# Stick-breaking keys unpadded, with score matmuls on 64 rows

**Trace summary.** The page is one execution under the profiler, slowest core; times in us unless marked ns, Lnnn a source line. Parts: engine busy times, 40 slices in busy tenths (PEclk is TensorE's granted clock), DMA queues, the critical chain, the costliest instruction groups (busy, mean ns, idle before and its releaser), DMA issues.

```text
span 3403.3 us, 59473 instructions; the slowest of 8 cores (3383.1 to 3403.3 us)
## 1 busy us (share of the span) xinstructions
PE 2458.4 (72%) x14704; PEld 1198.4 (35%) x14704; DVE 1433.5 (42%) x3146; ACT 1988.0 (58%) x4420; POOL 859.7 (25%) x1477
## 2 busy tenths in 40 slices
PE   4876666566757878787758766665767478788987
PEld 2433333244423433333324333333444234333333
DVE  4432222222125575757444322223230255757474
ACT  3469999766644343434234799997667443434342
POOL 2013232323223131313210222223232231313131
PEclk9999989899978999999879999998988789999789
DMA  5100000000059574847341000000000694847463
GB/s 117 50 14 2 1 2 2 1 2 1 1 118 137 86 101 79 106 81 96 65 114 38 14 2 2 1 2 1 1 1 1 134 128 92 99 83 98 68 93 63
DMA packets 211381, 178.64 MB, mean 52 GB/s; under 512 B 6000, under 2 KB 187248, under 8 KB 211056
## 3 DMA queue, kind: packets, MB, share of 16 engines
q0 software_dynamic: 195072, 119.29, 27.6%
q1 hardware_dynamic: 15984, 55.53, 4.9%
HBM read 277.30 MB, written 16.78 MB: 86 GB/s over the span
## 4 chain that ended last, share of the span: by engine, by line
PE 37%; ACT 19%; issue 15%; DVE 14%; DMA 7%; POOL 5%; ACTq 1%; another core or an unknown queue 1%; DVEq 1%; POOLq 0%; SPq 0%
PE pb L629 10%; ACT arena L733 5%; DMA arena<-w_up 4%; ACT arena L775 4%; PE pb L618 4%; DVE arena L1014 4%; DVE arena L1013 4%; PE pb L499 4%; ACT arena L725 3%; PE pb L564 3%; PE pb L474 3%; PE pb L505 2%; ACT arena L810 2%; POOL arena L1070 2%; PE pb L605 2%
## 5 line engine op out<-in xcount | busy, mean ns | idle before, releaser
L618 PE MATMUL pb<-arena 128*128 128x512 bf16 x2816 | 661.3, 392 | 131.7 <-DMA arena<-w_up 123.9
L837 DVE TENSOR_TENSOR arena<-arena 128x512 bf16<-128x512 bf16 (+6 forms) x972 | 299.9, 325 | 727.8 <-PE pb L505 478.6
L499 PE MATMUL pb<-arena,cbf_sb 128*128 128x512 bf16 (+3 forms) x640 | 234.3, 366 | 314.4 <-POOL arena L1070 215.4
L618 PEld LDWEIGHTS pb<-arena 128*128 128x128 bf16 x2816 | 272.9, 100 | 518.2 <-issue 258.8
L775 ACT ACTIVATE arena<-pb 128x512 bf16<-128x512 f32 (+3 forms) x640 | 316.4, 532 | 113.3 <-PE pb L578 67.3
L733 ACT ACTIVATE arena<-arena 128x512 bf16<-128x512 f32 (+3 forms) x640 | 375.9, 587 | 0.0
L810 ACT ACTIVATE arena<-pb,cw_sb 128x512 f32<-128x512 f32 x352 | 266.9, 773 | 175.0 <-PE pb L618 166.8
L629 PE MATMUL pb<-arena 128*128 128x512 bf16 x1408 | 330.2, 399 | 52.2 <-POOL arena L1117 52.2
L740 ACT ACTIVATE arena<-pb 128x512 bf16<-128x512 f32 (+3 forms) x640 | 348.6, 545 | 26.9 <-PE pb L505 14.6
L725 ACT ACTIVATE arena<-pb 128x512 f32<-128x512 f32 (+3 forms) x640 | 351.4, 549 | 11.9 <-PE pb L491 10.0
L1111 POOL DMA_DIRECT2D arena<-w_up x176 | 164.6, 939 | 596.6 <-PE pb L618 589.5
(11 more groups left out here) (119 smaller groups left out, 3235.6 us busy)
## 6 DMA issues: line engine op xcount, KB each, us to landing
arena<-w_up POOLq DMA_DIRECT2D x176, 512.0 KB, 6.9
arena<-x SPq DMA_DIRECT2D x64, 512.0 KB, 4.3
out<-arena SPq DMA_DIRECT2D x32, 512.0 KB, 2.9
arena<-w_down POOLq DMA_DIRECT2D x22, 512.0 KB, 42.1
arena<-w_in POOLq DMA_DIRECT2D x16, 552.0 KB, 23.1
arena<-w_out POOLq DMA_DIRECT2D x16, 256.0 KB, 19.6
arena<-w_uq POOLq DMA_DIRECT2D x6, 192.0 KB, 5.2
arena<-g_mix SPq DMA_DIRECT2D x2, 512.0 KB, 5.4
```

Source lines behind the costliest of these rows:

```text
L499: ins = pe.matmul(p[:, 0:n], lhsT=ntri, rhs=spt[:, 0:n], start=False, stop=not two, skip_group_check=True)
L618: ins = pe.matmul(p[:], lhsT=wup[gg % 3][:, kc, part * 128:(part + 1) * 128], rhs=h2T[:, kc, :], start=(kc == 0), stop=(kc == 7))
L837: return dve.tensor_tensor(out=out, in0=a, in1=b_, op=op)
```

**Starting point.**

| what | value |
|---|---|
| time, median of 3 runs | 3504.63 us (3396.0, 3504.63, 3513.2) |
| span of the profiled execution, slowest core | 3403.3 us (cores 3383.1 to 3403.3; for this execution only the span is known) |
| TensorE / ScalarE / VectorE / GpSimd busy | 72% / 58% / 42% / 25% |
| mean granted TensorE clock, core 5 | 0.918 |
| projections, first batch entry | until 206 us |
| first score matmul to last score matmul, both entries | 205.9 to 2347.5 us |

**Computes.**

```python
# stick-breaking attention, per head; S = 2048, Dh = 64
z = jnp.einsum('bqhd,bkhd->bhqk', qb, kb) * Dh ** -0.5
log_beta = jax.nn.log_sigmoid(z)
log_keep = jnp.where(visible, jax.nn.log_sigmoid(-z), 0.0)
tail = lax.cumsum(log_keep, axis=3, reverse=True) - log_keep
a = jnp.where(visible, jnp.exp(log_beta + tail), 0.0)
out = jnp.einsum('bhqk,bkhd->bqhd', a.astype(v.dtype), vb)
```

**Change tried.** The keys are stored as the queries are: two heads in one tile of 128 rows. The memset of the padded tile and the waits on it are gone. Each key bank is evicted whole by one engine, ScalarE for even i and VectorE for odd i. The score matmul of head h takes rows 0 to 63 or 64 to 127 of keys and queries, by h being even or odd.

```diff
-                bk.use((b, "qk", T, i), 4 + qkv % 2, 1 if i < 4 else 2)
+                bk.use((b, "qk", T, i), 4 + qkv % 2)
...
-        KTz_flat = A1.take([128, 8 * S], BF16)
-        KTz = KTz_flat.rearrange("p (a b) -> p a b", a=8)
-        KT = KTz_flat[:, 0:4 * S].rearrange("p (a b) -> p a b", a=4)
+        KT = A1.take([128, 4, S], BF16)
...
-                        pe.matmul(p[:, 0:hi - lo], lhsT=KTz[:, h, kb * 128:(kb + 1) * 128], rhs=QT[:, h // 2, lo:hi], start=True, stop=True).then_inc(full[s0 % 4])
+                        pe.matmul(p[:, 0:hi - lo], lhsT=KT[(h % 2) * 64:(h % 2) * 64 + 64, h // 2, kb * 128:(kb + 1) * 128],
+                                  rhs=QT[(h % 2) * 64:(h % 2) * 64 + 64, h // 2, lo:hi], start=True, stop=True).then_inc(full[s0 % 4])
...
-                        elif i >= 4:
-                            act.wait_ge(d_ktz, b + 1)
-                            evac(key, KTz[0:64, 2 * (i - 4), T * 512:(T + 1) * 512], p[0:64, :])
+                        elif i >= 4 and i % 2 == 0:
+                            evac(key, KT[:, i - 4, T * 512:(T + 1) * 512], p[:])
...
-                        elif i >= 4:
-                            dve.wait_ge(d_ktz, b + 1)
-                            evac(key, KTz[64:128, 2 * (i - 4) + 1, T * 512:(T + 1) * 512], p[64:128, :])
+                        elif i >= 4 and i % 2 == 1:
+                            evac(key, KT[:, i - 4, T * 512:(T + 1) * 512], p[:])
...
-                pool.memset(KTz_flat, 0.0).then_inc(d_ktz)
```

More of the change, by code:

```diff
@@ L365, in build_program @@
         d_csq, d_cms, d_crms, d_krc = sem("d_csq"), sem("d_cms"), sem("d_crms"), sem("d_krc")
-        d_ktz, d_trig, d_trv, d_kro = sem("d_ktz"), sem("d_trig"), sem("d_trv"), sem("d_kro")
+        d_trig, d_trv, d_kro = sem("d_trig"), sem("d_trv"), sem("d_kro")
         d_sp, d_spm, d_lkz, d_lks, d_am, d_av = sem("d_sp"), sem("d_spm"), sem("d_lkz"), sem("d_lks"), sem("d_am"), sem("d_av")
```

**Estimate beforehand.** The prediction took ScalarE to set the pace in the stick-breaking stage. Its terms, 7 + 4 + 6 - 10 = 7 us faster, up to 17 us, led to 3490 us from the median of 3504.63 us, range 3372 to 3520 us.

**After the run.** Slower: a run takes 3.7% more time than it did.

The changed kernel took 3528.93 us (median of 4 runs, 3520.41 to 3574.35), the kernel before 3450.43 us (median of 4, 3396.0 to 3513.2). The ratio is 1.0366, with a 95% interval of 1.0338 to 1.0394: it is slower by 3.7%. The ratio leaves out runs in which one die was slowed (it compares 3396 us with 3520 to 3534 us), so it is not the quotient of the two medians.

What follows compares the result with a forecast made beforehand.

Steps and rivals of the forecast that it cites:

- the 17 us that it named as the most: Whole kernel: the gain if less is lost to the changes of rows, up to 17 us instead of 7 us.
- the score matmul keeps its columns, so its mean 370 ns should stay: Stick-breaking stage: with its columns unchanged, the score matmul on 64 rows should still take 370 ns on average.
- ScalarE sets the pace, most of TensorE's loss is hidden.: Stick-breaking stage: ScalarE idles only 6.3 and 13.1 us; TensorE mostly waits for the softplus, hiding most row-change loss.
- The changes of row count: Stick-breaking stage: TensorE loses time changing between 64 and 128 rows twice per piece; 10 us over both batches.
- The memset: Projection stage: without it the front chain starts about 12 us earlier; gain 7 us in first batch, 4 in second.
- The key evictions: Projection stage: one per bank instead of two saves about 0.7 us on the chain, eight times: 6 us.
- The way to the other side: Stick-breaking stage: drains and uncovered weight loads make TensorE set the tick; 96 us, 3590 us; slower by over 2%: 0.10.

**Why the prediction was wrong.**

**What was measured.** The change was forecast to leave the kernel about where it was (3490 us from 3504.63 us, 0.4% faster), and it is slower by 3.7% (1.0338 to 1.0394). The terms of the forecast add up to 7 us, which is 3498 us; 3490 us leans towards the 17 us that it named as the most. That the measured median, 3528.93 us, is only 39 us off is luck: the forecast started from a high one of times between 3396 and 3513 us. What the change does was missed by over 4%.

**The step that failed: "the score matmul keeps its columns, so its mean 370 ns should stay".** It went to 516 ns, and a 128-row matmul beside it, which the change does not touch, went from 367 to 515 ns. The mean granted clock of the stick-breaking stage fell from 0.94 to 0.56 (230 to 640 us, core 1), that is mostly to the level of 1.2 GHz. The lower clock is the main cause of the loss: this stage took 148 us more over both batch entries (895.5 to 1043.6 us on core 1), and all the rest got 20 us shorter. With padded keys and all else as before, the 64-row score matmul alone gave 1.0451 times the time of before; with unpadded keys and a score matmul on all 128 rows the kernel was at 0.9941. The forecast treated time per column as fixed, and asked of the 64 rows only what they do to their own matmul, not what they do to the clock of every matmul around them.

**Low clock, and not more work.** One more 128-row matmul in front of each 64-row one brought the clock to 1.00 and the kernel to 1.0024 of before, 3.3% under the changed kernel, although TensorE had one more matmul of the same columns to stream in each piece. A second 64-row matmul in that place left the clock at 0.57 on the same core (up to 0.72 on others of its die) and gave 1.0721. These two kernels differ in nothing but the rows of that matmul. With 96 rows, where no change of rows costs time, the clock was 0.84 and the stage 20 us longer than with 128 (922.0 against 901.7 us).

The Trainium skill, "TensorE: Matmul & The Clock Gate", Part 1, says that the default state is throttled and that activity releases it. This case agrees as to the two levels and the fall after the wait at the start of the stage. Its traces also show that busy time alone does not decide: the changed kernel stood at 0.50 with TensorE busy for 3.00 of 3.00 us, while the kernel before held 1.00 with 1.87 of 3.00 us.

**"ScalarE sets the pace, most of TensorE's loss is hidden."** ScalarE did set it at the full clock: before, it was idle for 6.3 and 13.1 us ahead of its two bank reads in 450 us. At the low clock, TensorE's order of work came through: 25.6 and 27.3 us of idle time in the same places. TensorE's slack was real but smaller than a halved clock takes. Nor was it the softplus alone that TensorE waited for, as the forecast had it: of 157.1 us of idle time ahead of the first tail matmul, 46.5 us ended with ScalarE's ln and 107.1 us with GpSimd's mask.

**The changes of row count, put at 10 us on the path.** At the full clock this held about: 0.1 us per change, two per piece, of which 15 us came through in the stage (934.7 against 919.3 us with and without changes, at the same clock). The size rests on one profile each. At the low clock, where the changed kernel was for most of the stage, a change took 0.13 us (0.53 us from start to start, against 0.41 us with 96 or 128 rows), and more of it came through: some 0.07 us per piece by a comparison of single pieces in the traces, an estimate, which is about a quarter of what a piece lost and about 40 us over 640 pieces. So 10 us was too small there; no run has the low clock all through the stage without the changes. The Trainium skill, "TensorEngine Tiling (Array Packing)", Key Properties, says that a change of tiling mode drains the engine. The start-to-start times, 0.31 to 0.32 us across a change and 0.22 us without, agree that a change costs time; the trace shows the weight load coming no earlier than the matmul there, and does not tell a drain from that.

**The memset, put at 11 us.** The reading was right: the memset had held the small cast, which went from 12.35 to 0.17 us. The size was too large. The first projection matmul starts 3.9 us earlier in the first entry (49.75 to 45.89 us), where it now waits 3.94 us for the weights, which land last. In the second entry it is 3.3 us, counted from the first weight load; what holds it there stays open.

**The key evictions, put at 6 us.** Too small. From the first projection matmul to the first score matmul it is 10.9 us less in each entry on core 5, and 8 us less by the medians of the eight cores (156 to 148 us). Before, each key bank needed both engines, and each engine had to come past its norm work first. In the first entry on core 5, TensorE's idle time in that stretch falls from 16.6 to 10.2 us, and the waits of the query and key matmuls (L474) for VectorE's evictions are gone (us in total, times, longest us):

```profile
PE pb L474 <- DVE arena L827: 6.2, 3, 2.1
```

The kernel before, core 5, in one chunk:

```profile
115.24 1.28 DVE L869 SCALAR_TENSOR_TENSOR arena<-arena,stat 128x1024 bf16<-128x1024 f32 x1 [0.17 <-DVE stat L866]
116.56 1.30 DVE L827 CAST arena<-pb 64x512 bf16<-64x512 f32 x2
...
117.40 0.81 PE L474 MATMUL pb<-arena 128*128 128x512 bf16 x3 [2.07 <-DVE arena L827]
```

TensorE stands still for 2.07 us until VectorE has done its half of a bank after the norm (L869). After, the same 32 matmuls run in one piece:

```profile
101.15 7.48 PE L472 MATMUL pb<-arena 128*128 128x512 bf16 x32
```

The forecast counted one eviction of 0.52 us on the chain and missed the wait of TensorE ahead of it, which stands in the same chain, as the eviction of 0.70 us at 116.56 us. The rest of the 10.9 us is TensorE's own busy time, 139.6 to 135.0 us, at a mean clock of 0.97 before and 0.99 after. Together the two gains were forecast at 17 us, and the kernel with all rows and unpadded keys was 20 us faster.

**The way to the other side, TensorE setting the tick, 3590 us.** The side was the right one, and TensorE's waits did reach ScalarE, but by the clock. The changes of rows, named as the reason, were worth some 15 us at the full clock, and an estimated quarter of the loss at the low one; with the clock at 1.00, the changes in place and one matmul more per piece, the kernel was at 1.0024 of before.

**What to carry to other kernels.**

Leaving array rows out of a matmul does not shorten it (0.39 us with 64 rows, 0.38 us with 128, at the full clock), and it can cost the clock of the matmuls beside it: here zero padding to 128 rows was worth 4.5%. Where a stage holds the full clock with TensorE idle part of the time, look at the granted clock of that stage after any change to the rows of its matmuls, before waits are studied. Storage and evictions may be had apart from the matmul's form: unpadded keys and one eviction per bank were worth 0.6%, and what remains is to find a way of giving the matmul 128 useful or zero rows.

**What the runs showed of the hardware.**

- The granted clock depended on rows, at equal columns: 0.94 in the stage with 128 rows (half of them zeros; 0.93 with keys in all), 0.84 with 96, 0.56 with 64 (core 1). How rows are weighed stays open; two 64-row matmuls (0.57 to 0.72) did not do what one of 128 rows did (1.00).
- A more loaded TensorE ran at a higher clock: 0.94 with one 128-row score matmul per piece, 0.99 with two.
- A change between 64 and 128 rows took 0.1 us of TensorE at 2.4 GHz and 0.13 us at 1.2 GHz. One between 96 and 128 rows took nothing that the starts show (0.41 us at 1.2 GHz, as with 128 rows throughout).
- A cast of 128x16 elements on VectorE took 12.35 us beside a GpSimd memset and 0.17 us without it.
